# Head products and attention in half tiles of the array, output projections in three float32r products

### What is the reference?

```python
def _attend(q, k, v):                      # 8 heads, 64 channels (MLA: 64 + 32 rotary), blocks of 128 queries
    def block(qi):
        s = jnp.einsum('bhgqd,bhkd->bhgqk', qi, k).astype(jnp.float32) * scale
        p = jax.nn.softmax(s, axis=-1).astype(v.dtype)
        return jnp.einsum('bhgqk,bhkd->bhgqd', p, v)
...
# _mla: heads from the low ranks
q = (_rms_norm(p[..., :r0], qa_g) @ w_qup).reshape(b_, t_, MLA_HEADS, MLA_NOPE + MLA_ROPE)
kv = (_rms_norm(p[..., r0:r1], kva_g) @ w_kvup).reshape(b_, t_, MLA_HEADS, MLA_NOPE + MLA_V)
...
# output projection, each layer
x = x + mod[2] * (jnp.concatenate([ya, yb], -1) @ w_out)
```

### What does the change do?

Attention handles units in pairs: the scores of two units are issued alternately (in layer 0 they lie on different halves of the array's rows), then come the transposes of the first, the mix of the pair before, with the two heads alternating between output partitions 0 and 64, and the transposes of the second. The probabilities get four buffers instead of two. In the MLA heads stage two q or k products (64 channels each) and four rotary products (32 each) are issued alternately into parts of one bank's partitions, and VectorE copies half of the results. The output projection rounds activations and weights to float32r (hi), keeps the rest (lo), and adds hi x hi, hi x lo and lo x hi; ScalarE and VectorE make them. Some tensors are freed earlier for room.

```diff
@@ -661,15 +661,11 @@
 
 def stage_attention(nc, g, units):
 
-
-
-
-
     widest = max(u[1].shape[1] for u in units)
     with ExitStack() as stack:
         a = Arena(nc, stack)
-        probs = a.sb("probs", [P, 2, widest])
-        probs_t = a.sb("probs_t", [P, 2, widest])
+        probs = a.sb("probs", [P, 4, widest])
+        probs_t = a.sb("probs_t", [P, 4, widest])
         neg_max = a.sb("neg_max", [P, 2, 1])
         sums = a.sb("sums", [P, 2, 1])
         inverse = a.sb("inverse", [P, 2, 1])
@@ -678,27 +674,29 @@
             "out_kept", "own_v")
         block = a.block()
         ps = g.ps
-        n_units = len(units)
+        n_pairs = len(units) // 2
         assert widest <= 2 * BANK
         TURN = 4 * BANK
 
         def scores_at(u, lo, hi):
             return ps[:, (u % 2) * 2 * BANK + lo:(u % 2) * 2 * BANK + hi]
 
-        def output_at(u):
-            at = (6 + u // 2 % 2) * BANK
+        def output_at(p):
+            at = (6 + p % 2) * BANK
             return slice(at, at + P)
 
         @block.tensor
         def _(pe):
-            def scores(u):
-                q, k = units[u][0], units[u][1]
-                n = k.shape[1]
-                if u >= 2:
-                    pe.wait_ge(exps_ready, u - 1)
-                for lo, hi in halves(n):
-                    last = nc.tensor.matmul(scores_at(u, lo, hi), q, k[:, lo:hi], start=True, stop=True)
-                last.then_inc(scores_ready, 1)
+            def scores(p):
+                if p:
+                    pe.wait_ge(exps_ready, 2 * p)
+                parts = halves(units[2 * p][1].shape[1])
+                for i, (lo, hi) in enumerate(parts):
+                    for u in (2 * p, 2 * p + 1):
+                        q, k = units[u][0], units[u][1]
+                        last = nc.tensor.matmul(scores_at(u, lo, hi), q, k[:, lo:hi], start=True, stop=True)
+                        if i == len(parts) - 1:
+                            last.then_inc(scores_ready, 1)
 
             def turn(u):
                 pe.wait_ge(probs_ready, u + 1)
@@ -706,28 +704,31 @@
                     pe.wait_ge(probs_t_ready, u)
                 for i in range(units[u][1].shape[1] // P):
                     last = nc.tensor.transpose(ps[:, TURN + i * P:TURN + (i + 1) * P],
-                                               probs[:, u % 2, i * P:(i + 1) * P], g.ident[:])
+                                               probs[:, u % 4, i * P:(i + 1) * P], g.ident[:])
                 last.then_inc(transposed, 1)
 
-            def mix(u):
-                _, k, v, p0, _ = units[u]
-                tiles = k.shape[1] // P
-                pe.wait_ge(probs_t_ready, u + 1)
-                if u >= 4:
-                    pe.wait_ge(out_kept, (u // 2) - 1)
+            def mix(p):
+                tiles = units[2 * p][1].shape[1] // P
+                pe.wait_ge(probs_t_ready, 2 * p + 2)
+                if p >= 2:
+                    pe.wait_ge(out_kept, p - 1)
                 for i in range(tiles):
-                    last = nc.tensor.matmul(ps[p0:p0 + 64, output_at(u)], v(i), probs_t[:, u % 2, i * P:(i + 1) * P],
-                                            start=(i == 0), stop=(i == tiles - 1))
+                    for u in (2 * p, 2 * p + 1):
+                        v, p0 = units[u][2], units[u][3]
+                        last = nc.tensor.matmul(ps[p0:p0 + 64, output_at(p)], v(i),
+                                                probs_t[:, u % 4, i * P:(i + 1) * P],
+                                                start=(i == 0), stop=(i == tiles - 1))
                 last.then_inc(mixed, 1)
 
             scores(0)
-            for u in range(n_units):
-                if u + 1 < n_units:
-                    scores(u + 1)
-                turn(u)
-                if u:
-                    mix(u - 1)
-            mix(n_units - 1)
+            for p in range(n_pairs):
+                if p + 1 < n_pairs:
+                    scores(p + 1)
+                turn(2 * p)
+                if p:
+                    mix(p - 1)
+                turn(2 * p + 1)
+            mix(n_pairs - 1)
 
         @block.vector
         def _(dve):
@@ -746,22 +747,24 @@
                 dve.wait_ge(exps_ready, u + 1)
                 own(nc.vector.reciprocal(inverse[:, u % 2], sums[:, u % 2]))
                 own.settle()
-                nc.vector.tensor_scalar(probs[:, u % 2, 0:n], probs[:, u % 2, 0:n], inverse[:, u % 2], None,
+                nc.vector.tensor_scalar(probs[:, u % 4, 0:n], probs[:, u % 4, 0:n], inverse[:, u % 2], None,
                                         ALU.mult).then_inc(probs_ready, 1)
 
-            def output(u):
-                if u % 2 and u > 0:
-                    dve.wait_ge(mixed, u + 1)
-                    nc.vector.tensor_copy(units[u][4], ps[:, output_at(u)]).then_inc(out_kept, 1)
+            def output(p):
+                dve.wait_ge(mixed, p + 1)
+                nc.vector.tensor_copy(units[2 * p + 1][4], ps[:, output_at(p)]).then_inc(out_kept, 1)
 
             maximum(0)
-            for u in range(n_units):
-                normalise(u)
-                if u + 1 < n_units:
-                    maximum(u + 1)
-                output(u - 2)
-            output(n_units - 2)
-            output(n_units - 1)
+            maximum(1)
+            for p in range(n_pairs):
+                normalise(2 * p)
+                normalise(2 * p + 1)
+                if p + 1 < n_pairs:
+                    maximum(2 * p + 2)
+                    maximum(2 * p + 3)
+                if p:
+                    output(p - 1)
+            output(n_pairs - 1)
 
         @block.scalar
         def _(act):
@@ -769,25 +772,27 @@
                 n = units[u][1].shape[1]
                 act.wait_ge(max_ready, u + 1)
                 if u >= 2:
-                    act.wait_ge(transposed, u - 1)
                     act.wait_ge(probs_ready, u - 1)
-                nc.scalar.activation(probs[:, u % 2, 0:n], scores_at(u, 0, n), ACT.Exp,
+                if u >= 4:
+                    act.wait_ge(transposed, u - 3)
+                nc.scalar.activation(probs[:, u % 4, 0:n], scores_at(u, 0, n), ACT.Exp,
                                      bias=neg_max[:, u % 2], accum_out=sums[:, u % 2]).then_inc(exps_ready, 1)
 
             def keep_turned(u):
                 n = units[u][1].shape[1]
                 act.wait_ge(transposed, u + 1)
-                if u >= 2:
-                    act.wait_ge(mixed, u - 1)
-                nc.scalar.copy(probs_t[:, u % 2, 0:n], ps[:, TURN:TURN + n]).then_inc(probs_t_ready, 1)
+                if u >= 4:
+                    act.wait_ge(mixed, u // 2 - 1)
+                nc.scalar.copy(probs_t[:, u % 4, 0:n], ps[:, TURN:TURN + n]).then_inc(probs_t_ready, 1)
 
             exps(0)
-            for u in range(n_units):
-                if u:
-                    keep_turned(u - 1)
-                if u + 1 < n_units:
-                    exps(u + 1)
-            keep_turned(n_units - 1)
+            exps(1)
+            for p in range(n_pairs):
+                if p + 1 < n_pairs:
+                    exps(2 * p + 2)
+                    exps(2 * p + 3)
+                keep_turned(2 * p)
+                keep_turned(2 * p + 1)
 
 
 def build(nc, d, out, until=99, keep=None):
@@ -1232,26 +1237,64 @@
     n = T - t0
     with ExitStack() as stack:
         a = Arena(nc, stack)
-        summed, kept = a.sem("summed", "kept")
+        y_hi = a.sb("y_hi", [P, DK, n], F32R)
+        y_lo = a.sb("y_lo", [P, DK, n], F32R)
+        w_hi = a.sb("w_out_hi", [P, 2, DK, P], F32R)
+        w_lo = a.sb("w_out_lo", [P, 2, DK, P], F32R)
+        y_hi_ready, y_lo_ready, w_hi_ready, w_lo_ready, summed, kept = a.sem(
+            "y_hi_ready", "y_lo_ready", "w_hi_ready", "w_lo_ready", "summed", "kept")
         block = a.block()
         ps = g.ps
+
+        def block_of(m):
+            return w[:, :, m * P:(m + 1) * P]
 
         @block.tensor
         def _(pe):
             for m in range(DK):
+                pe.wait_ge(w_lo_ready, m + 1)
                 if m >= 4:
                     pe.wait_ge(kept, m - 3)
                 at = (m % 4) * 1024
                 for k in range(DK):
-                    for lo, hi in halves(n):
-                        last = nc.tensor.matmul(ps[:, at + lo:at + hi], w[:, k, m * P:(m + 1) * P], y_t[:, k, lo:hi],
-                                                start=(k == 0), stop=(k == DK - 1))
+                    if m == 0:
+                        pe.wait_ge(y_lo_ready, k + 1)
+                    for i, (u, y) in enumerate(((w_hi, y_hi), (w_hi, y_lo), (w_lo, y_hi))):
+                        for lo, hi in halves(n):
+                            last = nc.tensor.matmul(ps[:, at + lo:at + hi], u[:, m % 2, k], y[:, k, lo:hi],
+                                                    start=(k == 0 and i == 0), stop=(k == DK - 1 and i == 2))
                 last.then_inc(summed, 1)
+
```

(100 more changed lines are left out.)

### What did one profiled run look like?

The page is one execution under the profiler, slowest core; times in us unless marked ns, Lnnn a source line. Parts: engine busy times, 40 slices in busy tenths (PEclk is TensorE's granted clock), DMA queues, the critical chain, the costliest instruction groups (busy, mean ns, idle before and its releaser), DMA issues. The chain is left out here.

```text
span 5943.0 us, 34963 instructions
## 1 busy us (share of the span) xinstructions
PE 1850.0 (31%) x9653; PEld 1330.0 (22%) x9653; DVE 4635.7 (78%) x7521; ACT 687.3 (12%) x973; POOL 2720.2 (46%) x2768
## 2 busy tenths in 40 slices
PE   6987888800000000000000089677670000000001
PEld 5854875700000000000000054333360000000001
DVE  3145752199999999999999813699329999999998
ACT  2124221100000000000000113444110000000000
POOL 0000320045676676767777400154005567677774
PEclk8978988955555555555555589888885555555555
DMA  4111011168999999999999610111127899999997
GB/s 150 50 59 61 5 29 64 70 243 318 374 393 402 350 409 343 410 372 374 410 409 410 263 38 1 31 46 46 67 72 314 317 356 410 377 369 409 409 410 281
DMA packets 477615, 1473.71 MB, mean 248 GB/s; under 512 B 55510, under 2 KB 124876, under 8 KB 474860
## 3 DMA queue, kind: packets, MB, share of 16 engines
q0 software_dynamic: 368640, 1342.34, 58.0%
q1 hardware_dynamic: 104336, 120.65, 6.2%
q10 hardware_dynamic: 4444, 8.48, 0.4%
HBM read 1458.72 MB, written 12.58 MB: 248 GB/s over the span
## 5 line engine op out<-in xcount | busy, mean ns | idle before, releaser
L1393 POOL DMA_INDIRECT rows<-peer_u,expert x1280 | 1228.0, 959 | 1279.2 <-DVE expert L1540 729.5
L1595 DVE SCALAR_TENSOR_TENSOR banks<-rows,weight,banks 128x1024 f32<-128x1024 f32 x1260 | 1534.9, 1284 | 5.8 <-DMA rows<-peer_v,expert 5.7
L1589 DVE CUSTOM_DVE_ANT_0 junk<-rows,banks 128x1024 f32<-128x1024 f32 x1280 | 1495.7, 1213 | 31.4 <-DMA rows<-peer_u,expert 19.6
L1393 POOL DMA_INDIRECT rows<-peer_v,expert x1280 | 1212.4, 947 | 458.4 <-issue 224.5
L1414 PE MATMUL banks<-ident,y_tok 128*128 128x128 f32 x80 | 19.7, 427 | 3088.4 <-DVE y_tok L1558 3088.4
L1414 PEld LDWEIGHTS banks<-ident,y_tok 128*128 128x128 f32 x80 | 15.7, 223 | 3091.1 <-DVE y_tok L1558 3091.1
L2110 POOL TENSOR_TENSOR prods<-s,cos 128x512 f32<-128x512 f32 x64 | 81.1, 1268 | 646.2 <-DVEq L2095 646.2
L1004 POOL TENSOR_TENSOR z<-expo,keep_k 128x384 f32<-128x384 f32 x28 | 30.9, 1108 | 640.9 <-ACT expo L980 640.9
L1407 PE MATMUL banks<-ident_r,h_hi 128*128 128x128 f32 x80 | 33.6, 420 | 530.2 <-DVEq L1611 516.7
L1440 ACT COPY y_tok<-banks 128x1024 f32<-128x1024 f32 x10 | 10.1, 1012 | 1576.0 <-DVEq L1611 1576.0
L1970 PE MATMUL banks<-u_t,b_t 128*128 128x512 f32 (+1 forms) x256 | 127.9, 660 | 106.7 <-DVEq L2074 105.8
(11 more groups left out here) (367 smaller groups left out, 5560.6 us busy)
## 6 DMA issues: line engine op xcount, KB each, us to landing
rows<-peer_u,expert POOLq DMA_INDIRECT x1280, 9.5
rows<-peer_v,expert POOLq DMA_INDIRECT x1280, 9.8
peer_wq_in<-peer_wq SPq DMA_DIRECT2D x16, 1024.0 KB, 5.4
ada_ring<-ada_w SPq DMA_DIRECT2D x32, 512.0 KB, 4.0
y_t<-ev_w_in SPq DMA_DIRECT2D x12, 1024.0 KB, 5.1
ada_ring<-ada_w SPq DMA_DIRECT2D x6, 2048.0 KB, 9.6
scores<-score_out SPq DMA_DIRECT2D x10, 1024.0 KB, 3.9
score<-scores SPq DMA_DIRECT2D x10, 1024.0 KB, 7.8
```

Source lines behind the costliest of these rows:

```text
L1393: pool.indirect_dma_start(out=ring[:, at % RING, :], out_offset=None, in_=tables[kind == "v"], in_offset=bass.IndirectOffsetOnAxis(ap=expe ...
L1589: last = nc.vector.tensor_tensor_reduce(out=junk[:, s % 2], in0=row, in1=tile_h(t), scale=1.0, scalar=0.0, op0=ALU.mult, op1=ALU.add, accu ...
L1595: last = nc.vector.scalar_tensor_tensor(out=acc(s % 2), in0=row, scalar=weight[:, t, s:s + 1], in1=acc(s % 2), op0=ALU.mult, op1=ALU.add)
```

### How fast was the old version?

| Stage | stretch, us | TensorE busy, us | granted clock |
|---|---|---|---|
| attention, layer 0 | 366 to 542 | 170.78 | 0.83 (0.50 to 0.55 until 430, then 1.00) |
| output projection, layer 0 | 878 to 965 | 84.33 | 0.98 |
| MLA heads | 3529 to 3632 | 91.83 | 0.86 |
| attention, layer 1 | 3632 to 3755 | 117.03 | 0.98 |
| output projection, layer 1 | 4213 to 4272 | 56.80 | 0.97 |

### Faster or slower?

Run time went down by 1.6%.

The changed kernel takes 5849.95 us, median of 8 runs (5842.84 to 5854.11), against 5943.0 for the kernel before (8 runs, 5940.09 to 5949.97): ratio 0.984, 95% interval 0.9829 to 0.9851, 93 us less. The profiled execution has a span of 5845.2 us.

A forecast was written before the change was run, and what follows sets the result against it. TensorE was taken to be busy nearly throughout all five changed stages, so work leaving it leaves the time. Savings of 36 + 25 + 0 + 12 + 7 = 80 us from 5943 gave 5864 us, range 5835 to 5908.

The forecast's parts named there:

- MLA heads, forecast 36 us: MLA heads stage: q, rotary q and k products issued side by side save 36 us, if half tiles overlap.
- half tiles of columns overlap: MLA heads: products on different column halves run together, inferred from two layer 0 score products leaving four records within 1.23 us.
- The forecast's own count: MLA heads: eight q, eight rotary q, eight k products, about 2.6 us each, become ten: 26 us for 64.
- Attention of layer 0, forecast 25 us: Layer 0 attention: pairs side by side save 14 us in 768-key units and 11 us in 256-key units.
- the chain of a pair: Layer 0 attention: scores, first maximum, two exponentials, transposes' copy, second transposes in sequence; 6.6 us a pair, 3.3 a unit.
- The 768-key units: Layer 0 attention: 3.74 us of TensorE a unit becomes 3.3 us, saving 14 us in 32 units.
- the 256-key units: Layer 0 attention: units at half clock go from 2.8 to about 2.1 us, saving 11 us.
- Attention of layer 1, forecast 0: Layer 1 attention: scores stay serial, the chain is about 7.1 us a pair against 7.2, saving nothing.
- Output projections, forecast 12 and 7: Output projections: float32r products replace float32; 15 less 3 gives 12 us with 768 columns, 10 less 3 gives 7 with 512.
- the cost that was put at 3 us a layer: Output projections: rounding at the start takes 3 us off each layer's saving.
- The way to slower: Whole kernel: TensorE idles a third of the chain, clock stays 0.5, column halves don't overlap: 5965 us; slower 0.03.

### Why was the prediction right?

Forecast were 5864 us with a range of 5835 to 5908; measured 5849.95, 93 us less than before. The main cause is TensorE time that is saved in stages which it bounds. Products in different parts of the array run at the same time. With the products put in one part of the array again, 35.9 of the 38.1 us saved in the MLA heads were lost, and 23.5 of the 40.6 saved in the attention of both layers. Three float32r products for one float32 product give 15.5 us by the whole kernel, 20.1 by the stretches of the two output projections.

**MLA heads, forecast 36 us, measured 38.1.** That half tiles of columns overlap had no row of its own; it was taken over from two score products on different rows. It holds: two k products take 2.58 us, where one took 2.63. The forecast's own count, 24 products of 2.6 us that become ten, gives 38 and not 36. With every product written from partition 0 and the copies still shared, the stage went back from 64.7 to 100.6 us and the kernel to 5883.25. The Trainium skill ("TensorEngine Tiling (Array Packing)", section "Key Properties") says that different tiles can load weights and multiply in parallel, and the traces agree: 16 records in different halves took 2.58 us, in the same half 5.16.

**Attention of layer 0, forecast 25 us, measured 38.5.** The mechanism was right: TensorE stops being the bound, and the chain of a pair becomes it. With the mix alone issued one head after the other TensorE did 0.9 us more per pair, and the pair stayed at 6.07 us. The 768-key units saved 21.2 us for 14, the 256-key units 17.3 for 11. Two sizes were off, and one sum.

- The chain was put at 6.6 us a pair and is 6.06: scores to the first maximum 1.59, that maximum 0.99, two exponentials 0.90 and 0.87 to the copy, the copy 0.94 to the transposes, these 0.77. I had counted 1.1 for each exponential, by adding the accumulator read of 193 ns, but the next instruction starts within 0.9 us. The terms I gave also add up to 6.46 and not 6.6. Together this is 0.5 us in 16 pairs, 8 us.
- The granted clock was taken to stay at 0.5 (1.2 GHz) as long as before. Before, it was at 0.5 until about 428 us with TensorE busy all through; in the changed kernel it rose at about 381. Two pairs near 400 us fell back to half clock, after TensorE had been idle for 2.34 us. What the early rise is worth can be read from the kernel with the scores and the mix both issued one head after the other: its 256-key pairs still overlapped, all at half clock, and took 28.9 us, where the changed kernel took 25.5 and the one before 42.9. So 14.0 us are saved at half clock, where 11 were forecast (a unit takes 1.87 us, not 2.1), and 3.3 more go with the clock.

The change also orders the units anew: the scores of a pair, the first transposes, the mix of the pair before, the second transposes. With this order kept, but no two products of a pair in different halves of the array, layer 0's attention took 154.5 us, TensorE bound the pair at 7.15 us, and the kernel took 5872.44. So of the 38.5 us the overlap is 19.6. The other 18.9 go with the order of units and with the clock: 5.9 behind the first 768-key scores, where the order at full clock is worth 7.48 less 7.15 us in 16 pairs, 5 us, and 13.0 ahead of them. There a pair took 5.14 us at half clock (two units took 5.62 before), and the last four, at full clock, took 12.75 us together. At 5.14 each they would have taken 20.6, so an estimate from these rows is that 7.8 of the 13.0 are the clock and 5.2 the order. The clock rose at about 384 us without overlap, so overlap is not needed for the early rise. Whether the new order brings it was not tried.

**Attention of layer 1, forecast 0, measured 2.1 us.** The total was near, but partly by luck. The pair was forecast at 7.1 us for 7.2 and took 6.73, so 13 pairs in the middle of the stage saved 6.0 us. The ends gave 4.0 of it back: the third pair's scores started 16.3 us after the first, where they started after 14.4, and from the last pair's scores to the end it took 13.8 us for 11.7. At the start TensorE waited for the first exponentials, and the granted clock stayed at 0.61 to 0.71 until 3560 us, 15 us into the stage, where before it was 1.00 from 3640, 8 us into it. Without overlap of the mix the stage takes 121.5 us for 117.6. Alternating the two heads' scores gains nothing on 96 rows and holds back the first maximum: with the scores issued one head after the other the pair fell from 6.73 to 6.29 us, the stage from 117.6 to 111.8, and the kernel to 5838.38. The change left this behind.

**Output projections, forecast 12 and 7, measured 12.8 and 7.3 us.** Six float32r products of a k step took 1.04 us (879.64 to 880.68) where float32 took 1.29 for the same 768 columns. With the projections alone back in float32 the kernel took 5865.45 us, 15.5 more; by stretches 12.9 and 5.7. At the start TensorE waits for rounding, the cost that was put at 3 us a layer. Timeline of the changed kernel, layer 0:

```profile
842.12 1.04 ACT L1273 CAST w_out_hi<-w_out 128x1024 fp32r<-128x1024 f32 x1 [9.67 <-PEq L1156]
843.08 5.96 ACT L1277 CAST y_hi<-y_t 128x768 fp32r<-128x768 f32 x8
843.20 1.22 DVE L1285 TENSOR_TENSOR w_out_lo<-w_out,w_out_hi 128x1024 fp32r<-128x1024 f32 x1 [4.21 <-ACT w_out_hi L1273]
844.34 6.16 DVE L1291 TENSOR_TENSOR y_lo<-y_t,y_hi 128x768 fp32r<-128x768 f32 x7
845.44 0.98 PE L1264 MATMUL banks<-y_hi,w_out_hi 128*128 128x512 f32 x2 [7.51 <-DVE y_lo L1291]
```

The first product starts 3.3 us after the first cast, in layer 1 3.1 (4123.56 to 4126.61), and later casts run beside the products.

**The way to slower did not come.** It was a clock that stays at half because TensorE idles in the chain. TensorE was idle a quarter of layer 0's attention, and the clock was 1.00 from 440 to 488 us; the stretch averages 0.89, against 0.83 before. Only short stretches fell to half: two pairs near 400 us, the last transposes of layer 0 (494 to 500 us), and the start of layer 1. The forecast put this way at 5965 us, but its terms, 59 us more in layer 1, nothing from layer 0 and the heads, 19 less in the projections, add up to 5984.

### What carries over to other kernels?

Where heads or groups fill half or a quarter of TensorE's rows or columns, put neighbours in different parts of the array: in a stage bound by TensorE two halves then take the time of one (2.58 us for 5.16), and four quarters a quarter of the time (four rotary products 2.71 us for 10.41). It saved 38 us of 103 here. Once TensorE is no longer the bound, write down the chain of the stage by its rows; further overlap then buys nothing (0.9 us more of mix per pair cost nothing), and operations issued in turn should be those that overlap. Issued in turn where they cannot, they only delay the first result: 0.44 us a pair in layer 1, and 5.8 us of its stage.

### What did the hardware show that I had not expected?

Overlap needs little help from the order of issue. With both column parts of one head issued ahead of the other's, four records of each, the eight still took 1.57 us; on the same rows they took 2.84. With all twelve mix records of one head ahead of the other's, the 24 took 2.46 us, between 1.53 in turn and 2.83 in one half of the array. On the same half the 24 records start 2.77 us before the next transposes, 0.115 us each, so the difference of 0.37 us is about three records. The scores overlapped wholly with four records of the other head ahead of them. An estimate from these rows is that TensorE reaches three to four records ahead for a free part of the array, which is two float32 products. The Trainium skill ("TensorE: Matmul & The Clock Gate", section "The mechanism") says that matmuls start and end strictly in order; eight records in the time of four, issued head by head, don't agree, and the measurement decides.

In the traces of all seven kernels with the new order the granted clock rose between about 376 and 399 us, at different times even for the same attention code: about 381 in the changed kernel, 376 with only the MLA heads altered, 392 with only the projections altered. In the kernel before it rose at 428, but of that one there is a single trace, so how much of the difference is the order of units stays open. TensorE had been busy all through from 370 to 428 us there.
